# Order of weight splits, norm, squares and table loads in a two-layer decoder trunk

### Which function is being tuned?

```python
def rms_norm(x, g):
    y = xf * lax.rsqrt(jnp.mean(xf * xf, axis=-1, keepdims=True) + NORM_EPS)
    return y * g

def swiglu_ffn(h, w_up, w_down):
    gate, up = jnp.split(h @ w_up, 2, axis=-1)
    return (jax.nn.silu(gate) * up) @ w_down

for l in range(DEPTH):
    x = x + 0.5 * swiglu_ffn(rms_norm(x, norm_ffn1[l]), ffn1_up[l], ffn1_down[l])
    h = rms_norm(x, norm_mix[l])
    ...                                   # pooling and attention, gated and merged
    x = x + merged @ w_out[l]
    x = x + 0.5 * swiglu_ffn(rms_norm(x, norm_ffn2[l]), ffn2_up[l], ffn2_down[l])
return rms_norm(x, final_norm)
```

### What was edited?

Four things are changed. At the beginning, the pieces of the second weight tile are split before the second quarter of the norm's second half, on ScalarE and VectorE, and the squares run between pieces. At the second layer, the third weight tile is split before all or part of the norm's second half, and the squares follow the norm. The zero matmuls on TensorE are 14 with 4 more between the first two transposes, where they were 24. The tables for the rotary angles and the pooling windows are loaded behind the first norm's powers, and no longer wait for the last weight piece. At the end, the last quarter of the rows is multiplied by the gain first and by the row's factor afterwards, and VectorE does this gain product before the last mean.

```diff
--- before.py
+++ after.py
@@ -49,7 +49,7 @@
 NCH = FF // CH
 KCH = CH // P
 GROUP = 2048
-WARM = 24
+WARM, KEEP = 14, 4
 RING = 3
 N512 = 512
 PAIRS = HEADS // 2
@@ -224,6 +224,7 @@
         warm_set = sem("warm_set")
         first_hi, first_lo = sem("first_hi"), sem("first_lo")
         final_x, final_sq, final_part = sem("final_x"), sem("final_sq"), sem("final_part")
+        final_last = sem("final_last")
         final_ms, final_rstd, final_gained = sem("final_ms"), sem("final_rstd"), sem("final_gained")
         const_landed, out_landed = sem("const_landed"), sem("out_landed")
         gain_landed, latg_landed, bias_landed = sem("gain_landed"), sem("latg_landed"), sem("bias_landed")
@@ -459,7 +460,6 @@
             pool.memset(neg_one[:, :], -1.0).then_inc(exponent_set, 1)
             def load_tables():
 
-                pool.wait_ge(first_landed[1][3], 16)
                 pool.dma_start(rotary, c_rotary).then_inc(pos_landed, 16)
                 pool.dma_start(pos_row_i, positions[0:1, :].to_broadcast([P, S])).then_inc(pos_landed, 16)
                 with nc.allow_non_contiguous_dma(reason="256 positions"):
@@ -592,8 +592,8 @@
                 pool.wait_ge(x_landed[1][t], 16)
                 gained(1, t)
             pool.sem_inc(x_ready.sem, QUARTERS)
+            norm_rsqrt(0, 0)
             load_tables()
-            norm_rsqrt(0, 0)
             rotary_angles()
             assert step[0] == ROT_STEPS, step[0]
             for L in range(DEPTH):
@@ -624,6 +624,31 @@
                 piece = slice(k * N512, (k + 1) * N512)
                 act.activation(w_hi[:, a, piece], raw[:, a, piece],
                                ACT.Copy).then_inc(first_hi if k < 3 else w_hi_done.sem, 1)
+
+            def first_squares(t):
+                for h in range(2):
+                    act.wait_ge(x_landed[h][t], 16)
+                if t:
+                    act.wait_ge(sq_done.sem, sq_done.upto(0, t))
+                act.activation(square_junk, x[:, t, :], ACT.Square,
+                               accum_out=stat[:, NSQ + t:NSQ + t + 1]).then_inc(sq_done.sem, 1)
+
+            def begin():
+                first_split(0, 0)
+                norm_one(0, 0, 0, 0)
+                first_split(0, 1)
+                norm_one(0, 0, 0, 1)
+                first_split(0, 2)
+                first_split(0, 3)
+                first_squares(0)
+                first_split(1, 0)
+                norm_one(0, 0, 1, 0)
+                first_split(1, 1)
+                first_squares(1)
+                first_split(1, 2)
+                first_split(1, 3)
+                norm_one(0, 0, 1, 1)
+                split(0, 0, 2, None, 1)
 
             def split_mix(L, m):
                 if m < MIX_GROUPS:
@@ -835,23 +860,13 @@
             act.activation(table_junk[:, :], half_neg[:, 0:1], ACT.Silu)
             for L in range(DEPTH):
                 if L == 0:
-                    first_split(0, 0)
-                    norm_one(L, 0, 0, 0)
-                    first_split(0, 1)
-                    norm_one(L, 0, 0, 1)
-                    first_split(0, 2)
-                    first_split(0, 3)
-                    norm_one(L, 0, 1, 0)
-                    first_split(1, 0)
-                    norm_one(L, 0, 1, 1)
-                    for k in range(1, 4):
-                        first_split(1, k)
+                    begin()
                 else:
                     split(L, 0, 1, None, 1)
                     norm(L, 0, 0)
+                    split(L, 0, 2, None, 1)
                     norm(L, 0, 1)
-                squares(L, 0)
-                split(L, 0, 2, None, 1)
+                    squares(L, 0)
                 ffn(L, 0)
                 split_mix(L, 1)
                 norm(L, 1, 0)
@@ -963,9 +978,9 @@
                 update(L - 1, 3, 1, 1)
                 split(L, 0, 1)
                 norm_low(L, 0, 1, 0)
+                split(L, 0, 2)
                 norm_low(L, 0, 1, 1)
                 mean_squares(L, 0)
-                split(L, 0, 2)
 
             def first_split(a, k):
 
@@ -995,11 +1010,11 @@
                 norm_low(0, 0, 0, 1)
                 first_split(0, 2)
                 first_split(0, 3)
+                first_split(1, 0)
                 norm_low(0, 0, 1, 0)
-                first_split(1, 0)
-                norm_low(0, 0, 1, 1)
                 for k in range(1, 4):
                     first_split(1, k)
+                norm_low(0, 0, 1, 1)
                 mean_squares(0, 0)
                 split(0, 0, 2)
 
@@ -1018,9 +1033,12 @@
                         final_mean(0)
                 for h in range(2):
                     final_scale(0, h)
-                    if h == 0:
-                        final_mean(1)
-                final_scale(1, 1)
+                dve.wait_ge(final_x, 4)
+                times(xs[:, 1, half(1)], x[:, 1, half(1)], gain[:, half(1)]).then_inc(final_last, 1)
+                final_mean(1)
+                dve.wait_ge(final_last, 1)
+                dve.wait_ge(final_rstd, 2)
+                dve.tensor_scalar(xs[:, 1, half(1)], xs[:, 1, half(1)], rstd(1), None, ALU.mult).then_inc(out_rows[1], 1)
 
             def final_mean(t):
                 part, ms = stat[:, LMS + t:LMS + t + 1], stat[:, NMS + t:NMS + t + 1]
@@ -1642,10 +1660,16 @@
 
             pe.sem_inc(w_used.sem, RING)
             pe.wait_ge(warm_set, 1)
-            for _ in range(WARM):
-                nc.tensor.matmul(psum[:, 3, :], small_T[:, 0, 0:P], small_T[:, 0, P:5 * P], start=True, stop=True)
+
+            def keep_clock(count):
+                for _ in range(count):
+                    nc.tensor.matmul(psum[:, 3, :], small_T[:, 0, 0:P], small_T[:, 0, P:5 * P], start=True, stop=True)
+
+            keep_clock(WARM)
             pe.wait_ge(ident_landed, 16)
             for t in range(TB):
+                if t:
+                    keep_clock(KEEP)
                 turn_norm(0, 0, 0, t)
             for L in range(DEPTH):
                 ffn(L, 0)
```

### What did one profiled run look like?

One profiled execution on the slowest core, in us unless ns is written; L12 is line 12 of the kernel. 1 busy time (PEld: TensorE's weight loads), 2 busy tenths in 40 slices (PEclk: granted clock), 3 DMA queues, 4 the chain that ended last, 5 costly groups with the idle time before them and its releaser, 6 DMA issues.

```text
span 1141.3 us, 14796 instructions
## 1 busy us (share of the span) xinstructions
PE 1124.7 (99%) x5576; PEld 950.0 (83%) x5576; DVE 651.3 (57%) x616; ACT 530.0 (46%) x599; POOL 118.7 (10%) x115
## 2 busy tenths in 40 slices
PE   7999999999999999999999999999999999999997
PEld 5888888988998888888878888888899888888886
DVE  4555445766766655544565544556677575554454
ACT  5434444555653453444444443436466445344442
POOL 4960000300120100000020000011001101000000
PEclk9999999999999999999999999999999999999999
DMA  9667555653544655556567555538444355655650
GB/s 302 224 232 239 184 184 166 198 178 123 175 148 148 189 198 184 184 184 191 186 205 257 184 184 184 185 103 276 140 136 167 130 184 168 219 184 184 186 182 37
DMA packets 140487, 208.61 MB, mean 183 GB/s; under 512 B 5184, under 2 KB 103616, under 8 KB 139936
## 3 DMA queue, kind: packets, MB, share of 16 engines
q1 hardware_dynamic: 137456, 196.69, 53.4%
q0 software_dynamic: 2128, 9.80, 2.5%
q10 hardware_dynamic: 864, 1.57, 0.4%
HBM read 207.00 MB, written 1.05 MB: 182 GB/s over the span
## 4 chain that ended last, share of the span: by engine, by line
PE 96%; DVE 1%; ACT 1%; POOL 1%; issue 0%; POOLq 0%; ACTq 0%; DVEq 0%
PE psum L1305 31%; PE psum L1307 30%; PE psum L1306 30%; PE psum L1373 2%; PE psum L1323 1%; PE psum L1646 1%; DVE w_lo L891 1%; POOL xs L538 0%; PE psum L1514 0%; ACT w_hi L618 0%; ACT xT L638 0%; PE psum L1498 0%; DVE xT L891 0%; ACT scores L646 0%; PE psum L1547 0%
## 5 line engine op out<-in xcount | busy, mean ns | idle before, releaser
L891 DVE TENSOR_TENSOR w_lo<-raw,w_hi 128x2048 fp32r<-128x2048 f32 (+7 forms) x228 | 438.0, 1933 | 260.5 <-ACT w_hi L618 258.4
L618 ACT ACTIVATE w_hi<-raw 128x2048 fp32r<-128x2048 f32 (+6 forms) x220 | 359.1, 1646 | 182.6 <-PE psum L1307 168.5
L1305 PE MATMUL psum<-w_hi,xT 128*128 128x512 f32 (+2 forms) x992 | 389.8, 393 | 7.4 <-DVE scores L1060 4.5
L1307 PE MATMUL psum<-w_hi,xT 128*128 128x512 f32 (+2 forms) x992 | 383.5, 387 | 0.0
L1306 PE MATMUL psum<-w_lo,xT 128*128 128x512 f32 (+2 forms) x992 | 382.6, 386 | 0.0
L1305 PEld LDWEIGHTS psum<-w_hi,xT 128*128 128x128 f32 x992 | 186.7, 188 | 44.6 <-DVE w_lo L891 9.0
L1307 PEld LDWEIGHTS psum<-w_hi,xT 128*128 128x128 f32 x992 | 186.5, 188 | 37.4
L1306 PEld LDWEIGHTS psum<-w_lo,xT 128*128 128x128 f32 x992 | 187.0, 189 | 34.3
L1305 PE MATMUL psum<-w_hi,small_T 128*128 128x512 f32 x352 | 137.6, 391 | 0.0
L1307 PE MATMUL psum<-w_hi,small_T 128*128 128x512 f32 x352 | 137.0, 389 | 0.0
L1306 PE MATMUL psum<-w_lo,small_T 128*128 128x512 f32 x352 | 137.0, 389 | 0.0
(11 more groups left out here) (169 smaller groups left out, 960.9 us busy)
## 6 DMA issues: line engine op xcount, KB each, us to landing
raw<-ffn_up_dram SPq DMA_DIRECT2D x172, 512.0 KB, 4.7
raw<-ffn_down_dram SPq DMA_DIRECT2D x44, 1024.0 KB, 4.9
raw<-w_in_dram SPq DMA_DIRECT2D x20, 1024.0 KB, 5.3
raw<-w_attn_proj_dram SPq DMA_DIRECT2D x8, 1024.0 KB, 5.1
raw<-w_out_dram SPq DMA_DIRECT2D x8, 1024.0 KB, 5.0
raw<-w_uq_dram SPq DMA_DIRECT2D x8, 576.0 KB, 4.2
gates<-b_gate_dram POOLq DMA_DIRECT2D x4, 1024.0 KB, 8.1
raw<-w_ukv_dram SPq DMA_DIRECT2D x8, 512.0 KB, 3.9
```

Of the source, the lines that this page charges most:

```text
L618: last = act.activation(dst(w_hi[:, r, :]), src(raw[:, r, :]), ACT.Copy)
L891: return dve.tensor_tensor(dst, a, b, ALU.subtract)
L1305: nc.tensor.matmul(dst, a_hi, b_hi, start=first, stop=False)
L1307: return nc.tensor.matmul(dst, a_lo, b_hi, start=False, stop=last)
```

### How long did it take before?

| | us |
|---|---|
| median of three runs | 1142.74 |
| the profiled execution's own time | 1143.08 |
| its span in the trace | 1141.3 |
| TensorE matmuls busy (share of the span) | 1124.7 (99%) |
| VectorE busy | 651.3 (57%) |
| ScalarE busy | 530.0 (46%) |
| GpSimd busy | 118.7 (10%) |
| mean ns, VectorE low part of a 128x512 norm quarter (xT, L891) | 688 |
| mean ns, ScalarE high part of the same (xT, L638) | 599 |

### Did it help?

Run time stayed within half a per cent, down by 0.48%.

The changed kernel takes 1136.65 us (median of five runs, 1136.25 to 1139.14), against 1142.74 us before. The ratio is 0.9952, with a 95% interval of 0.9938 to 0.9965: 6.1 us or 0.5% faster. The profiled execution took 1137.44 us, with a span of 1135.6 us against 1141.3 us.

The account below looks back on a forecast made before the run. TensorE, busy 99% of the span, was taken to bound the kernel. The terms -4.0 - 1.7 - 2.1 + 1.0 = -6.8 us gave 1136.0 us from 1142.7, range 1134.0 to 1139.5.

Parts of the forecast that it names:

- The term for the clock: Beginning, behind the gated product's wait: the granted clock of 0.73 over 6.30 us would no longer fall, 1.7 us less.
- the working behind the start of the second stage: Beginning: first product ends about 24.0 us instead of 26.1, the next starts at 24.7 instead of 28.68, 4.0 us less.
- The 0.7 us wait that is left: Beginning, between the first product and the next: a remaining TensorE wait, claimed not to lower the clock.
- its strongest way to no gain: First product: clock falls after 14 warm-up matmuls and waits; 48 at half rate add about 9.6 us, giving about 1143.5 us.
- The half microsecond from the shorter warm-up: Beginning: first transposes start as soon as their rows exist, about 0.5 us for the first product.
- At the second layer 2.1 us: Second layer: the 2.12 us wait for the gated product goes, as the third tile is split before the last transposes.
- a loss of 1.0 us: End: the last mean stands behind a scaling and a product, moving from 1135.97 to about 1137.4; end about 1.0 us later.
- The power: End, on GpSimd: 0.99 us beside a busy VectorE, may take 0.55 us.
- The later tables: Beginning: nothing needs the tables before the mixer, and they no longer compete with the first weights; no size given.

### Why the prediction of 1136.0 us came out close, and where it missed

The forecast was 6.8 us less, as 4.0 + 1.7 + 2.1 - 1.0 us. Measured were 6.1 us less, 1136.65 us. The direction, the places and most of the mechanism were right. The term for the clock, and the working behind the start of the second stage, were not.

The main cause is the order of work on ScalarE and VectorE at the beginning. Put back alone, it gave 1141.11 us, where two kernels on the same chip that kept it, and had only the table loads or only the warm-up put back, took 1136.59 and 1137.02 us. So it is worth 4.1 to 4.5 us. With the old order, TensorE waited 1.31 us for a piece of the second weight tile and 2.06 us for the first gated product, much as before the change. The mechanism was forecast so: weight pieces first, squares in ScalarE's idle time.

Its size was forecast as 4.0 us for an earlier start of the second stage, the up product of the second hidden chunk, and 1.7 us for the clock. That start was put at 24.7 us instead of 28.68. The changed kernel's profile had it at 26.11 us. In five other kernels, which kept the new order and had one other thing altered, the clock was full there and it came at 24.43 to 24.82 us. So 24.7 us was met at full clock, but partly by luck. It was put together from a first product that ends at 24.0 us and a wait of 0.7 us behind it. In those five profiles the first product ended at 24.6 to 25.0 us and there was no wait. The end at 24.0 us had counted 2.1 us less than the 26.1 us it read for the kernel before (by the trace 26.3 us), where the two savings it named, the wait of 1.31 us and the 0.5 us from the shorter warm-up, make 1.8; and the 0.5 us did not come.

The step that failed is the one on the clock: "The 0.7 us wait that is left should not cost the clock". That wait did not appear, but the clock fell earlier, inside the first product, behind a wait of 1.88 us that the sum had left out. The granted clock was 0.50 from 16 to 18 us. The forecast named this fall as its strongest way to no gain, with all 48 matmuls at half rate. It lasted only from 15 to 18.5 us. It cost about 1.5 us: with the table loads put back alone the first product had the same beginning (10.41 us) and nearly the same wait (1.90 us) at full clock, and the second stage began at 24.60 us against 26.11 us. Before the change the same loss stood one product later, so in this pair of profiles the beginning brought 4.1 us and not 5.7.

The median may hold some of the 1.7 us all the same. The profiled execution, which had the fall, took 1137.44 us with a mean granted clock of 0.997. Three others took 1136.25 to 1136.65 us with 0.998 or 0.999.

The half microsecond from the shorter warm-up did not reach anything. The first product began at 10.39 us instead of 10.91, but in five other kernels with the short warm-up it began anywhere from 10.41 to 11.14 us. In all profiles that left GpSimd's products where they were, the third weight piece was ready only at 13.9 to 14.2 us. With the long warm-up put back the kernel took 1137.02 us, and the second stage began at 24.52 us. The warm-up was worth nothing that could be measured.

The piece was that late because of GpSimd's two gain products of 128x512 values. Its low split on VectorE took 1.80 us beside them in the changed kernel and ended at 13.87 us, 0.55 us after they did. With GpSimd's products moved behind the splits it took 0.68 us, and the piece was ready at 13.21 us. TensorE's wait for it fell from 1.88 to 0.42 us, half of it because the product had begun later. This agrees with the Trainium skill, page "SBUF — State Buffer", section "SBUF: two separate sides": VectorE and GpSimd share a pair of ports, and whichever instruction takes it first holds it to its end while the other is blocked.

At the second layer 2.1 us were forecast, the length of the wait for the gated product, and the profiles give 2.3 us. The wait went as said: the product started at 582.40 us, with TensorE still busy. With that order put back alone the time was 1140.29 us, 3.3 to 3.7 us above the two kernels with only the table loads or only the warm-up put back (1136.59 and 1137.02 us). The term leaves out what a fall of the clock adds where it comes: in that kernel's profile the granted clock was 0.66 over 5.0 us behind the wait, 1.7 us more. Its two executions that kept a mean clock of 0.998 took 1138.61 and 1138.72 us, which is 2.1 us above the other two kernels at such a clock (median 1136.6 us), as forecast. The profile before the change had the wait without the fall, and the forecast was made from that profile.

At the end a loss of 1.0 us was forecast, and 0.8 us was measured in the profiles, from the start of VectorE's last addition to the end of the last scaling. The power did take 0.55 us instead of 0.99, as said, and ScalarE's scaling ended last. The mean came 1.26 us later behind the addition, where 1.4 us were forecast. With the old end put back the stretch was 3.72 us again instead of 4.51.

The later tables were forecast to do no harm, and to compete less with the first weights. The first half holds. The second was worth nothing: with the loads put back alone the kernel took 1136.59 us.

What stays open is what decides whether the clock falls in the first product. With the new order at the beginning it fell in one of six profiles. Only two of the six had the wait for the third piece in one stretch (1.88 and 1.90 us), and the clock fell in one of these two; in the others TensorE's waits for these pieces were 0.4 to 0.8 us. With the old order put back it fell in the first product as well, though the waits for pieces there were 0.43 and 0.21 us, behind one of 1.74 us for the rows. The medians of the runs mix executions with and without a fall: of 17 executions of the kernel before on one chip, four with a mean granted clock of 0.999 took 1141.36 to 1142.17 us, and five with 0.995 or 0.996 took 1144.33 to 1145.62 us. So the parts (4.1 to 4.5, 3.3 to 3.7, and -0.8 us) need not add up to the 6.1 us measured.

### What carries over to other kernels?

Where three engines hand a product on, order each engine's program by when TensorE needs the output, and put work that is needed last, here the squares and part of the norm, into idle time ahead of it. Price a wait on TensorE at its length plus a possible fall of the clock, which was 1.7 us for a wait of 2.1 us here, and give that a chance and not a certainty. On the tail, an extra pass ahead of the last reduction can lengthen the chain even if it shortens the last operation: here by 0.8 us.

### What was not expected of the hardware?

A low split of 128x512 on VectorE took 1.80 us where it began while GpSimd multiplied two 128x512 tiles from SBUF, and 0.68 us without that. The norm's low parts, which read PSUM and SBUF, took 0.69 us beside the same work of GpSimd.

The clock fell to half in some executions behind waits of 1.9 to 2.4 us, and did not in others behind waits of the same length: granted 0.50 from 16 to 18 us in the changed kernel after 1.88 us, 1.00 from 15 to 18.5 us after 1.90 us with the table loads put back; 0.66 from 584.5 to 589.5 us after 2.12 us at the second layer with that order put back, and 1.00 over the 5 us after the same 2.12 us in the kernel before.

The start differs from run to run as well. The same 14 warm-up matmuls took 5.03 us in the changed kernel's profile (median of one 556 ns) and 6.01 us in the one with the table loads put back (median 628 ns). The shortest took 387 and 397 ns, so both had slow and fast ones, though the granted clock reads 1.00 over these stretches. The Trainium skill, page "TensorE: Matmul & The Clock Gate", section "What's actually happening", says that the number of slow matmuls at the start of the same kernel differs between runs. The two traces agree, for kernels with the same warm-up.
